# Probabilities times values in three hi/lo passes, with the softmax division moved behind them

## The edit

The values are split into v_hi and v_lo (the cached ones too, which now land in a buffer of their own), and so is every turned chunk of probabilities: ACT copies all three chunks of a block as pT_hi, and DVE subtracts that copy from PSUM into pT_lo. Three fp32r matmuls take the place of the float32 one. The probabilities stay unnormalised. Once per unit DVE takes the four reciprocals and splits them, POOL multiplies them into an identity (a diagonal for each head), PE multiplies a matrix of ones with the diagonals, ACT copies the resulting rows to SBUF, and DVE multiplies the unit's output with them on its way out of PSUM. The short units keep their scaling and get the three passes. Some weight buffers of the merge stage move.

```diff
 def values(x, c):                                   # PE
-    pe.wait_ge(s[f"a_t_out{b}"], m + 1)
-    mm = pe.matmul(psum[... PV ...], vals[...], probT[b][g % 2][:], ...)
+    pe.wait_ge(s[f"a_t_hi{b}"], m + 1)
+    pe.matmul(o, v_hi[v], pT_hi[b][g % 2][:], start=(c == 0), stop=False)
+    pe.matmul(o, v_lo[v], pT_hi[b][g % 2][:], start=False, stop=False)
+    pe.wait_ge(s[f"a_t_lo{b}"], m + 1)
+    mm = pe.matmul(o, v_hi[v], pT_lo[b][g % 2][:], start=False, stop=last)
 def tail(x):                                        # PE
-    for c in range(x.keys // P)[-3:]:
-        values(x, c)
+    values(x, last - 2)
+    values(x, last - 1)
+    pe.wait_ge(s["a_dg"], 2 * x.u + 2)
+    pe.wait_ge(s["a_t_lo2"], uses(x, GRP - 1) + 1)
+    pe.matmul(psum[:, SPREAD:SPREAD + 512], ones_q[:], dg_hi[:]..., start=True, stop=False)
+    pe.matmul(psum[:, SPREAD:SPREAD + 512], ones_q[:], dg_lo[:]..., start=False, stop=True)
+    values(x, last)
 def block_(x, g):                                   # ACT
     for c in chunks(x, g):
-        if b == 1:
-            continue
-        turned_out(act, nc.scalar.copy, x, g, b, m)
+        act.wait_ge(s[f"a_turned{b}"], m + 1)
+        nc.scalar.copy(pT_hi[b][g % 2][:], psum[:, TP + 512 * b:TP + 512 * b + 512])
 def tail(x):                                        # ACT
-    act.wait_ge(s["a_pv_unit"], x.u + 1)
-    nc.scalar.copy(qT[...], psum[... PV ...])
+    act.wait_ge(s["a_spread"], x.u + 1)
+    nc.scalar.copy(inv_row[:]..., psum[:, SPREAD:SPREAD + 512])
 def block_(x, g):                                   # DVE
     for c in chunks(x, g):
-        if c % 3 == 1:
-            turned_out(dve, nc.vector.tensor_copy, x, g, 1, uses(x, g))
+        dve.wait_ge(s[f"a_t_hi{b}"], m + 1)
+        nc.vector.tensor_tensor(pT_lo[b][g % 2][:], psum[:, TP + 512 * b:TP + 512 * b + 512], pT_hi[b][g % 2][:], ALU.subtract)
 def after(x, g):                                    # DVE
-    own.step(nc.vector.reciprocal(einv[:, x.par, g:g + 1], esum[:, x.par, g:g + 1]))
-    nc.vector.tensor_scalar(v, v, einv[:, x.par, g:g + 1], None, ALU.mult)
+    if g < GRP - 1:
+        return
+    own.step(nc.vector.reciprocal(einv[:, x.par, :], esum[:, x.par, :]))
+    own.step(nc.vector.tensor_copy(inv_hi[:], einv[:, x.par, :]))
+    own.step(nc.vector.tensor_tensor(inv_lo[:], einv[:, x.par, :], inv_hi[:], ALU.subtract))
+def tail(x):                                        # DVE
+    dve.wait_ge(s["a_row"], x.u + 1)
+    dve.wait_ge(s["a_pv_unit"], x.u + 1)
+    nc.vector.tensor_tensor(qT[...], psum[... PV ...], inv_row[:], ALU.mult)
 # end of the projection stage: before, ACT and DVE copied every other chunk of values
+for n in range(6):                                  # ACT
+    nc.scalar.copy(hi, turned)
+nc.scalar.copy(v_hi[:, TILES:KEY_TILES, :], vc_raw[:])
+for n in range(6):                                  # DVE
+    nc.vector.tensor_tensor(lo, turned, hi, ALU.subtract)
+nc.vector.tensor_tensor(v_lo[:, TILES:KEY_TILES, :], vc_raw[:], v_hi[:, TILES:KEY_TILES, :], ALU.subtract)
```

More of the change, by code:

```diff
@@ L147, in build @@
         kT_lo = at("kT_lo", [P, KV, KEYS], F32R, RKV + 14 * KB)
-        vals = at("vals", [P, KEY_TILES, KV * HD], F32, RKV + 28 * KB)
+        v_hi = at("v_hi", [P, KEY_TILES, KV * HD], F32R, RKV + 28 * KB)
+        v_lo = at("v_lo", [P, KEY_TILES, KV * HD], F32R, RKV + 42 * KB)
+        vc_raw = at("vc_raw", [P, PAST // P, KV * HD], F32, RHL + 16 * KB)
         kraw = [stage, at("kraw1", [P, TOK], F32, RKV + 40 * KB)]
@@ L177, in v_chunk @@
             j, (g, w) = n // 3, GROUPS[n % 3]
-            return (vals[:, g // P:(g + w) // P, j * HD:(j + 1) * HD],
+            v = (slice(None), slice(g // P, (g + w) // P), slice(j * HD, (j + 1) * HD))
+            return (v_hi[v], v_lo[v],
                     psum[:, AUX[n % 2]:AUX[n % 2] + w].rearrange("p (t d) -> p t d", d=P))
@@ L250, in _ @@
                         sp.dma_start(kc_raw[:], io["cache_k"]).then_inc(s["cache_in"], 16)
-                        sp.wait_ge(s["k_fin"], 2)
-                        sp.dma_start(vals[:, TILES:KEY_TILES, :], io["cache_v"]).then_inc(s["cache_in"], 16)
+                        sp.dma_start(vc_raw[:], io["cache_v"]).then_inc(s["cache_in"], 16)
                     sp.dma_start(io["out_v"][j], vraw[j][:, 0:CTX]).then_inc(s["vout"], 16)
@@ L414, in _ @@
                         if n >= 2:
-                            pe.wait_ge(s["v_out_d" if n % 2 else "v_out_a"], n // 2)
+                            pe.wait_ge(s["v_out_d"], n - 1)
                         for r in range(w // P):
@@ L527, in _ @@
                 act.wait_ge(s["k_fin"], 2)
-                for n in range(0, 6, 2):
-                    act.wait_ge(s["v_ps"], n + 1)
-                    nc.scalar.copy(*v_chunk(n)).then_inc(s["v_out_a"], 1)
                 act.wait_ge(s["cache_in"], 32)
                 nc.scalar.copy(kT_hi[:, :, TOK:KEYS], kc_raw[:]).then_inc(s["cache_hi"], 1)
+                for n in range(6):
+                    hi, _, turned = v_chunk(n)
+                    act.wait_ge(s["v_ps"], n + 1)
+                    nc.scalar.copy(hi, turned).then_inc(s["v_out_a"], 1)
+                nc.scalar.copy(v_hi[:, TILES:KEY_TILES, :], vc_raw[:]).then_inc(s["cache_hi"], 1)
             @block.gpsimd
@@ L741, in _ @@
                     dve.sem_inc(s["k_fin"], 1)
-                for n in range(1, 6, 2):
-                    dve.wait_ge(s["v_ps"], n + 1)
-                    nc.vector.tensor_copy(*v_chunk(n)).then_inc(s["v_out_d"], 1)
+                for n in range(6):
+                    hi, lo, turned = v_chunk(n)
+                    dve.wait_ge(s["v_out_a"], n + 1)
+                    nc.vector.tensor_tensor(lo, turned, hi, ALU.subtract).then_inc(s["v_out_d"], 1)
+                dve.wait_ge(s["cache_hi"], 2)
+                nc.vector.tensor_tensor(v_lo[:, TILES:KEY_TILES, :], vc_raw[:], v_hi[:, TILES:KEY_TILES, :], ALU.subtract).then_inc(s["v_out_d"], 1)
         if last_block == 1:
-            return dict(vals=vals, qT=qT, kT_hi=kT_hi, kT_lo=kT_lo, mods=mods)
+            return dict(v_hi=v_hi, v_lo=v_lo, qT=qT, kT_hi=kT_hi, kT_lo=kT_lo, mods=mods)
         nc.clear_and_free_semaphores(early)
@@ L756, in build @@
         KM = KC + 4
-        wm_hi = [at(f"wm_hi{j}", [P, KM, P], F32R, RKV + (42 + 12 * j) * KB) for j in range(2)]
-        wm_lo = [at(f"wm_lo{j}", [P, KM, P], F32R, RKV + (48 + 12 * j) * KB) for j in range(2)]
+        wm_hi = [at(f"wm_hi{j}", [P, KM, P], F32R, o) for j, o in enumerate((RW, RKV + 42 * KB))]
+        wm_lo = [at(f"wm_lo{j}", [P, KM, P], F32R, o) for j, o in enumerate((RW + 6 * KB, RKV + 48 * KB))]
         wm_raw = at("wm_raw", [P, KM, PAIR], F32, RW + 12 * KB)
@@ L761, in build @@
         wo_raw = at("wo_raw", [P, KC, PAIR], F32, RW + 12 * KB)
-        wo_hi = [at(f"wo_hi{j}", [P, KC, P], F32R, RKV + (42 + 8 * j) * KB) for j in range(2)]
-        wo_lo = [at("wo_lo0", [P, KC, P], F32R, RKV + 46 * KB), at("wo_lo1", [P, KC, P], F32R, RW + 20 * KB)]
+        wo_hi = [at(f"wo_hi{j}", [P, KC, P], F32R, RW + 8 * j * KB) for j in range(2)]
+        wo_lo = [at(f"wo_lo{j}", [P, KC, P], F32R, RW + (4 + 16 * j) * KB) for j in range(2)]
         ost = [stage, at("ost1", [P, TOK], F32, RKV)]
@@ L774, in build @@
         prob = [at(f"prob{j}", [P, GRP, LAT_KEYS], F32, RHL + 24 * j * KB) for j in range(2)]
-        probT = [[at(f"probT{b}_{j}", [P, GRP * P], F32, RHL + (48 + 4 * b + 2 * j) * KB) for j in range(2)] for b in range(3)]
+        pT_hi = [[at(f"pT_hi{b}_{j}", [P, GRP * P], F32R, RHL + (48 + 4 * b + 2 * j) * KB) for j in range(2)] for b in range(3)]
+        pT_lo = [[at(f"pT_lo{b}_{j}", [P, GRP * P], F32R, RHL + (68 + 4 * b + 2 * j) * KB) for j in range(2)] for b in range(3)]
+        inv_hi = at("inv_hi", [P, GRP], F32R, RS + 4 * KB + 512)
+        inv_lo = at("inv_lo", [P, GRP], F32R, RS + 4 * KB + 544)
+        dg_hi = at("dg_hi", [P, GRP, P], F32R, RS)
+        dg_lo = at("dg_lo", [P, GRP, P], F32R, RS + 2 * KB)
+        inv_row = at("inv_row", [P, GRP, P], F32, RS)
+        ones_q = at("ones_q", [P, P], F32R, RS + 4 * KB)
         q_hi = [at(f"q_hi{j}", [P, GRP, P], F32R, RHL + (60 + 4 * j) * KB) for j in range(2)]
@@ L779, in build @@
         SCALE = HD ** -0.5
-        for n in ("q_hi_r q_lo_r scored neg_max exped normed turned0 turned1 turned2 t_out0 t_out1 t_out2 "
-                  "pv0 pv1 pv2 pv_unit pv_out dve_c fill").split():
+        for n in ("q_hi_r q_lo_r scored neg_max exped inv ones dg spread row turned0 turned1 turned2 t_hi0 t_hi1 t_hi2 t_lo0 t_lo1 t_lo2 "
+                  "pv_unit pv_out dve_c fill").split():
             s["a_" + n] = sem("b2_" + n)
-        for n in "q_hi q_lo scored neg_max exped normed turned out_a out_d pv pv_out".split():
+        for n in "q_hi q_lo scored neg_max exped normed turned out_hi out_lo pv pv_out".split():
             s["c_" + n] = sem("b2_short_" + n)
@@ L795, in build @@
         sprob = at("sprob", [P, GRP, CTX], F32, RW + 4 * KB)
```

(107 more changed lines are left out.)

## The computation

```python
def block_attention(q, k, v):          # 8 query heads, 2 key/value heads, head dim 128
    # queries in blocks of 128; 4 query heads share a key/value head
    s = jnp.einsum('bqkgd,bskd->bkgqs', qi, k) * scale
    p = jax.nn.softmax(s, axis=-1)
    return jnp.einsum('bkgqs,bskd->bqkgd', p, v)
```

## Baseline

| What | Value |
|---|---|
| Time, median of 3 runs | 1829.93 us |
| Profiled execution: its own time, its span | 1830.54 us, 1828.6 us |
| Busy PE, DVE, ACT, POOL over the span | 88%, 49%, 33%, 23% |
| 700 to 800 us (inside attention): busy PE, DVE, ACT | 97.88, 67.93, 44.83 us |
| the same stretch: granted TensorE clock | 1.00 |
| Copy of a turned chunk, 128x512 from PSUM: ACT, DVE | 587 ns, 692 ns |
| Scaling of a head's probabilities, 128x1536 (DVE) | 1020 ns |
| Latent units that overlap (about 646 to 1010 us) | 15 steps |

### Its profile

The page is one execution under the profiler, slowest core; times in us unless marked ns, Lnnn a source line. Parts: engine busy times, 40 slices in busy tenths (PEclk is TensorE's granted clock), DMA queues, the critical chain, the costliest instruction groups (busy, mean ns, idle before and its releaser), DMA issues. The chain is left out here.

```text
span 1828.6 us, 22400 instructions
## 1 busy us (share of the span) xinstructions
PE 1617.4 (88%) x8410; PEld 1279.4 (70%) x8410; DVE 899.6 (49%) x1244; ACT 603.1 (33%) x779; POOL 417.7 (23%) x232
## 2 busy tenths in 40 slices
PE   4899999999998799999999899989977599999910
PEld 3688888878887566666666688877866488888810
DVE  5560000016665666666766533431167556656559
ACT  5211111232312444444444500021133255555432
POOL 1111111113232400000000211211135234434353
PEclk9999999999999799999999999999988699999965
DMA  8133334230101600000000232231032378878555
GB/s 347 67 127 135 143 135 158 89 118 25 44 23 35 219 1 0 0 1 1 0 0 0 90 138 92 80 129 47 23 136 81 104 286 274 292 268 292 205 199 180
DMA packets 37888, 209.59 MB, mean 115 GB/s; under 512 B 4304, under 2 KB 5072, under 8 KB 27472
## 3 DMA queue, kind: packets, MB, share of 16 engines
q1 hardware_dynamic: 30352, 181.68, 26.8%
q0 software_dynamic: 7488, 27.27, 4.6%
HBM read 168.03 MB, written 49.28 MB: 119 GB/s over the span
## 5 line engine op out<-in xcount | busy, mean ns | idle before, releaser
L324 PE MATMUL psum<-h_hi,w_hi 128*128 128x512 f32 (+1 forms) x768 | 198.7, 367 | 7.3 <-DVE h_lo L624 5.5
L324 PE MATMUL psum<-h_lo,w_hi 128*128 128x512 f32 (+1 forms) x768 | 192.6, 359 | 0.0
L324 PE MATMUL psum<-h_hi,w_lo 128*128 128x512 f32 (+1 forms) x768 | 192.2, 359 | 0.0
L886 PE MATMUL psum<-probT,vals 128*128 128x512 f32 x384 | 190.9, 593 | 0.0
L947 ACT ACTIVATE prob<-psum,nmax 128x1536 f32<-128x1536 f32 x64 | 98.7, 1542 | 208.7 <-DVE nmax L1025 208.7
L539 POOL TENSOR_TENSOR w_lo<-w_raw,w_hi 128x1024 fp32r<-128x1024 f32 x32 | 77.1, 2412 | 346.7 <-ACT w_hi L451 346.7
L324 PEld LDWEIGHTS psum<-h_hi,w_hi 128*128 128x128 f32 x768 | 128.5, 190 | 34.6 <-issue 14.3
L902 PEld LDWEIGHTS psum<-ident,prob 128*128 128x128 f32 x768 | 93.0, 141 | 78.5 <-issue 72.5
L1022 DVE TENSOR_REDUCE rmax<-psum 128x1 f32<-128x512 f32 x192 | 129.2, 689 | 32.9 <-PE psum L878 32.8
L324 PEld LDWEIGHTS psum<-h_lo,w_hi 128*128 128x128 f32 x768 | 128.0, 189 | 22.9
L324 PEld LDWEIGHTS psum<-h_hi,w_lo 128*128 128x128 f32 x768 | 128.0, 189 | 22.9
(11 more groups left out here) (319 smaller groups left out, 3058.3 us busy)
## 6 DMA issues: line engine op xcount, KB each, us to landing
gu_raw<-in_w_gu SPq DMA_DIRECT2D x16, 2048.0 KB, 10.3
ada<-in_w_ada SPq DMA_DIRECT2D x20, 1024.0 KB, 4.8
w_raw<-in_w_in SPq DMA_DIRECT2D x16, 1024.0 KB, 4.8
dn_raw<-in_w_dn SPq DMA_DIRECT2D x16, 1024.0 KB, 8.1
ybuf<-yst SPq DMA_DIRECT2D x32, 512.0 KB, 7.9
gates<-gst SPq DMA_DIRECT2D x16, 640.0 KB, 2.9
wm_raw<-in_w_merge SPq DMA_DIRECT2D x4, 1536.0 KB, 7.3
xt<-in_x SPq DMA_DIRECT2D x10, 512.0 KB, 7.9
```

The source lines that it names most:

```text
L324: mm = pe.matmul(psum[:, par_sets[j] + g:par_sets[j] + g + w], a[j][:, k, :], b[:, k, g:g + w], start=(k == 0 and a is w_hi and b is h_hi) ...
L886: mm = pe.matmul(psum[:, PV + 512 * x.par:PV + 512 * x.par + 512], vals[:, x.key0 // P + c, x.kv * HD:(x.kv + 1) * HD], probT[b][g % 2][:] ...
```

## A guess before measuring

The prediction took a serial ring of ACT and DVE, 6.7 us a head, to bound attention: 15 steps at 28.1 against 24.2 us, +58, value splitting +4, last unit about 2 saved, giving 1889 us, range 1868 to 1915.

## Timing with the edit

Run time went up by 2.3%.

The changed kernel takes 1872.55 us (median of 4 runs, 1871.18 to 1873.94) against 1830.08 us for the kernel before (4 runs): 42.5 us more, a ratio of 1.0234 with a 95% interval of 1.0218 to 1.0250. The profiled execution took 1873.94 us, its span is 1871.9 us.

The account below looks back on a forecast made before the run.

Parts of the forecast that it names:

- PE would save some 25 us: PE in attention: shorter value passes save 2.0 us a unit, spreading costs 0.46; 5.6 us a head, 25 us less over 16 units.
- the overlapping steps: Attention, 15 steps of a unit: 28.1 us each against 24.2 before, +58 us in all.
- The ring of ACT and DVE: Each attention head: exponential 1.54, first copy 0.59, subtractions 2.05, maxima 2.08, to next exponential 0.41, handover 0.05; 6.7 us.
- The joint of two units: Once a unit the ring also takes three small reciprocal steps, about 0.55 us, and the output multiply, 0.7.
- The stages around: Outside the 15 steps: value splitting after the projection about +4 us, last unit about 2 us saved.
- The splitting of the values at the end of the projection: End of the projection: value splitting, now serial from ACT to DVE, estimated at +4 us.
- The last unit: End of attention: the last unit, without scores, saves about 2 us.
- That copies and subtractions would slip into gaps and PE go on pacing: Attention: they fit the ring's gaps, PE sets the pace and its 25 us come out, 1809 us; chance of faster 0.07.
- That PE's clock could fall: PE in attention: idle over a microsecond in every head, its granted clock could fall, lengthening the time; no size given.

## Looking back

### Why the prediction was right

**The main cause.** The change made the kernel slower because the subtractions of the low halves were put into a serial ring of ACT and DVE, which then paced attention in PE's place. Between two exponentials stand, in the program order of the two engines, ACT's hi copy, DVE's three subtractions and DVE's maxima; start to start these links made 6.23 us a head, where PE had paced at 5.97. With only the subtractions taken out (PE's passes, spreading and joints kept) the time fell from 1872.55 to 1808.64 us, below the 1830.08 of the kernel before; with every copy and wait kept and the subtractions cut to a quarter of their columns it was 1829.58 us, with 5.61 us a head. The cost lies in the length of the ring, not in PE's work. Both of these runs leave out the low half of the probabilities and do the same number of passes on PE.

The forecast of 1889 us was 16 us too long. The steps in which two units overlap (one step is a unit with its four heads, 15 of them) were put 23 us too long and the stages around them 7 us too short, so part of the nearness is two misses that cancel.

**PE would save some 25 us: right, and it could not be cashed in.** The sum was 2.0 us a unit from the shorter value passes less 0.46 for the two spreading passes. Three fp32r passes and four transposes hold PE for 1.13 us a chunk of 128 keys against 1.30. Without the subtractions a step took 22.6 us against 24.4 to 24.9, and the whole kernel 20 us less than the kernel before: 29 us less in the overlapping steps, with 8 us given back ahead of them (ACT's fifth long exponential starts at 648.96 us, before at 640.96). In the changed kernel PE was busy 87.56 us of 100 where it had been busy 97.88. The Trainium skill (Perfetto Trace Analysis, Engine Utilization) says that in a well-optimized kernel at least one engine should approach full utilization. The traces agree: of 100 us PE was busy 97.88 before, 87.56 in the slower changed kernel and 99.11 in the fastest one, without the subtractions.

**The ring of ACT and DVE: right, its length too long by 0.5 us.** The prediction said 6.7 us a head; measured were 6.23. It added three subtractions as 3 x 0.684 = 2.05 us and took the maxima at 2.08 us from a stretch in which they waited for PE's banks. Back to back three subtractions take 1.80 us to the next start and three maxima 1.91.

**The joint of two units: undersized.** Where one unit hands over to the next, the ring also takes the three small reciprocal steps, forecast at 0.55 us, and the output multiply, forecast at 0.7. The two gaps between exponentials there exceed 6.23 us by 1.08 (the small steps hold DVE's maxima back by 0.91 of it) and 0.71 (ACT's copy of the spread row of reciprocals, and the output multiply), 1.8 together instead of 1.25, and by 0.7 more in six of fourteen joints, where PE's clock fell. The misses of head and joint go opposite ways: a step of 28.1 us was forecast and 26.3 to 27.5 came. The step before was taken as 24.2 us and was 24.4 to 24.9, which made the forecast difference longer still. The overlapping steps cost 34.6 us instead of 58.

**The stages around: undersized.** The splitting of the values at the end of the projection cost 5.3 us instead of 4 (from the first transpose of values to the first scores 18.66 us against 13.37). The forecast gave the serial work of ACT and DVE as the reason; the order on ACT changed too: its first value copy started at 587.59 us before and at 594.75 after, since it now stands behind the cast of the cached keys, which waits for the load of the cached keys and values. No run separates the two. The four short context units ahead of the latent ones cost 4.0 us, which the sum did not have. They come with the three passes: the stretch from ACT's first to its fifth long exponential, in which they lie, was 35.61 us before, 39.64 in the changed kernel, 39.40 with the three passes alone and 36.57 with the moved division alone; which of the new copies, subtractions or passes in them makes the time was not tried. The last unit gave back 1.0 us, not 2.

**That copies and subtractions would slip into gaps and PE go on pacing: wrong, and its price about right.** It was the other side of the forecast, at 1809 us; the kernel without subtractions, which PE did pace, took 1808.64. That the two lie so close is partly luck: its overlapping steps gained 29 us where 25 was forecast, and the stretches ahead of them lost 8 where 4 was. The gaps were there, DVE being idle for over a third of the time in the changed kernel (62.51 us busy of 100), but in each head DVE spent 2.17 us of them waiting for ACT's first copy, which itself came after the exponential, so they could not take in the subtractions.

**That PE's clock could fall: it did, and weighed little.** PE waited 2.17 us in most joints until ACT had copied the spread row out of the PSUM bank that PE needed, and in six of them its granted clock fell to 0.50 behind the wait. With the row in another PSUM bank, so that this wait and the falls went, the kernel took 1868.94 us, 3.6 us less. The intervals of the two ratios overlap, but the trace has the saving where it should be: 4.1 us in the overlapping steps, six joints by 0.7.

**The two halves of the change are not additive.** The three passes alone, with each head's scaling kept, took 1920.45 us (91.5 more than the kernel before in the runs beside it), the moved division alone 1836.56 (8.0 more), both 1872.55. Alone, the division buys nothing, since the scaling it removes lay in slack, and costs its two spreading passes on PE. Beside the passes the same move takes 1.13 us a head out of the ring and is worth 48 us.

### What to carry to other kernels

Before work is moved off the busiest engine, write down the ring that the other engines' program orders make between two uses of the same buffer, and add it up by starts; if it comes near the pace of the busy engine, that engine's gain can't be had until the ring is cut. A link's place in program order counts, not how idle its engine is: taking the subtractions from a DVE that was busy 62.51 us of 100 was worth 64 us here, while taking away PE's longest wait was worth under 4. A half of a change that costs time alone can be the half that pays beside the other, so halves are to be measured with and without each other.

### What the runs showed of the hardware

Subtractions from PSUM of 128x512 last 684 ns each, but three in a row end 1.89 us after the first starts, so they start (1.89 - 0.684) / 2 = 0.60 us apart; the same holds for the maxima (681 ns each, three in 1.87 to 1.89 us). A sum of durations overstates such a row: 2.05 us for three subtractions that took 1.80 to the next start. Cut to 128 columns, a subtraction lasts 291 ns. The Trainium skill (VectorE: DVE Perf Modes, The TRN2 errata) gives (N + 151) / 0.96 ns for a float32 tensor_tensor add, 691 ns for 512 columns; by that formula an estimate for 128 columns is 291. The traces agree for the duration of one subtraction, 684 and 291 ns; in a row of them each costs less, as shown.

PE's granted clock fell in six of the fourteen joints, where its mean over the second gap was 0.78; in the others it stayed at 1.00. Windows of the changed kernel in one of the six, in the order from, to, length, busy PE, PEld, DVE, ACT, POOL, then granted clock, DMA share, GB/s:

```profile
765.00:766.00 1.00, 1.00 (x5) 0.90 (x4) 1.00 (x3) 0.91 (x3) 0.45 (x1) 0.50 0.00 0
766.00:767.00 1.00, 1.00 (x3) 0.79 (x3) 1.00 (x2) 0.20 (x1) 1.00 (x2) 0.50 0.00 0
767.00:768.00 1.00, 1.00 (x4) 0.73 (x3) 0.77 (x2) 0.00 (x0) 0.59 (x1) 0.50 0.00 0
...
769.00:770.00 1.00, 1.00 (x8) 0.83 (x7) 0.91 (x3) 0.00 (x0) 0.00 (x0) 1.00 0.00 0
```

After PE had waited 2.17 us, it worked at 0.50, the 1.2 GHz level, for about three microseconds, its score passes started 0.42 us apart instead of 0.23, and DVE's second and third maxima waited 0.40 and 0.16 us for them. The same wait of 2.17 us stands in the joint at 711 us with the granted clock at 1.00 throughout, so the wait alone does not decide it; with the wait gone the clock was 1.00 in every joint and none was that long. A fall need not cost time: with the three passes alone the clock also fell in four joints, to the same mean of 0.78, and their second gap was 7.85 or 7.86 us, as in the others (7.84 to 7.86).
